# Four-layer diffusion trunk on eight cores: new step orders in the differential attention, the Hyena mixer, the MLP and the front of the grouped-query attention

**Profiler page.** How to read it: one execution, slowest core, us unless ns; L and a number is a source line. 1 busy time by engine, 2 the same in 40 slices (tenths; PEclk the granted TensorE clock), 3 DMA queues, 4 the chain that set the end, 5 groups by cost and what they waited for, 6 DMA issues and landing times.

```text
span 3596.1 us, 50687 instructions; the slowest of 8 cores (3568.8 to 3596.1 us)
## 1 busy us (share of the span) xinstructions
PE 3152.9 (88%) x18244; PEld 1493.3 (42%) x18244; DVE 1773.6 (49%) x3014; ACT 1285.2 (36%) x1954; POOL 305.6 (8%) x399
## 2 busy tenths in 40 slices
PE   8996687668999989989997688899997898989997
PEld 2432344443444433344443222344443554644443
DVE  5552554445444433445345654453354656575338
ACT  4443234563122525641123568640232112124030
POOL 0000000000000100000000000000001332410000
PEclk9998899889999999999998899999998999999999
DMA  8868231006563775455645231184632111226131
GB/s 208 147 129 159 52 59 24 13 1 99 90 94 62 144 118 88 86 92 94 92 73 99 36 48 24 14 133 66 107 73 61 42 31 35 61 46 117 24 60 70
DMA packets 246648, 276.19 MB, mean 77 GB/s; under 512 B 14850, under 2 KB 224291, under 8 KB 246404
## 3 DMA queue, kind: packets, MB, share of 16 engines
q0 software_dynamic: 183600, 195.47, 35.8%
q1 hardware_dynamic: 62804, 77.48, 7.5%
HBM read 437.91 MB, written 26.28 MB: 129 GB/s over the span
## 4 chain that ended last, share of the span: by engine, by line
PE 71%; DVE 9%; ACT 8%; issue 6%; DMA 5%; SPq 0%; DVEq 0%; POOL 0%; ACTq 0%; POOLq 0%
PE psall L778 19%; PE psall L794 18%; PE psall L581 4%; PE psall L1999 4%; ACT PT L2343 4%; PE psall L1351 3%; PE psall L1033 3%; PE psall L1374 3%; PE psall L2092 2%; PE psall L1986 2%; PE psall L2133 2%; PE psall L1014 2%; PE psall L2151 2%; DMA tab<-na_tab 1%; ACT hT L609 1%
## 5 line engine op out<-in xcount | busy, mean ns | idle before, releaser
L778 PE MATMUL psall<-hT,ring 128*128 128x512 bf16 x3072 | 672.9, 381 | 28.4 <-ACT hT L609 28.4
L794 PE MATMUL psall<-ring,uT 128*128 128x512 bf16 x3072 | 668.3, 379 | 0.1
L2343 ACT ACTIVATE PT<-psall 128x1024 bf16<-128x1024 f32 (+4 forms) x480 | 457.5, 1012 | 220.8 <-PE psall L2092 133.8
L830 ACT ACTIVATE r<-psall 128x512 f32<-128x512 f32 x384 | 229.4, 600 | 764.7 <-PE psall L778 637.8
L778 PEld LDWEIGHTS psall<-hT,ring 128*128 128x128 bf16 x3072 | 300.8, 98 | 392.3 <-issue 37.2
L794 PEld LDWEIGHTS psall<-ring,uT 128*128 128x128 bf16 x3072 | 298.6, 98 | 361.5 <-issue 4.5
L664 DVE TENSOR_TENSOR psall<-psall,gate_bc 128x512 f32<-128x512 f32 x288 | 195.3, 694 | 455.2 <-PE psall L794 384.0
L872 DVE TENSOR_TENSOR uT<-r 128x512 bf16<-128x512 f32 x352 | 238.8, 690 | 361.5 <-ACT r L830 361.5
L1999 PE MATMUL psall<-ring,hT 128*128 128x512 bf16 x1056 | 267.3, 406 | 34.9 <-DVE rtB L2493 18.2
L2092 PE MATMUL psall<-qT,kT 64*128 64x512 bf16 (+4 forms) x896 | 175.8, 389 | 31.3 <-ACT PT L2343 24.2
L1585 DVE TENSOR_TENSOR t<-psall,Ht 128x512 f32<-128x512 f32 x192 | 122.6, 685 | 107.5 <-PE psall L1351 77.6
(11 more groups left out here) (216 smaller groups left out, 3864.9 us busy)
## 6 DMA issues: line engine op xcount, KB each, us to landing
ring<-mlp_w POOLq DMA_DIRECT2D x64, 1024.0 KB, 11.4
ring<-ada_w POOLq DMA_DIRECT2D x36, 1024.0 KB, 11.7
ring<-da_w_qkv POOLq DMA_DIRECT2D x14, 1024.0 KB, 14.1
ring<-na_w_qkv POOLq DMA_DIRECT2D x14, 1024.0 KB, 14.2
ada_ring<-ada_w POOLq DMA_DIRECT2D x12, 1024.0 KB, 12.5
tab<-na_tab POOLq DMA_DIRECT2D x16, 768.0 KB, 8.3
Ht<-Hscr SPq DMA_DIRECT2D x96, 128.0 KB
Hscr<-hst SPq DMA_DIRECT2D x80, 128.0 KB
```

The lines of the kernel that those rows point to most:

```text
L778: m = pe.matmul(k.ps[:, b, :], lhsT=slot[:, kc, mb * 128:(mb + 1) * 128], rhs=k.hT[:, kc, tb * 512:(tb + 1) * 512], start=(kc == 0), stop= ...
L794: m = pe.matmul(k.ps[:, b, :], lhsT=k.uT[:, kq * 8 + kc, t * 128:(t + 1) * 128], rhs=slot[:, kc, :], start=(kq == 0 and kc == 0), stop=(kq ...
L830: act.activation(k.r32[:, r % 4, :], k.ps[:, b, :], AF.Relu).then_inc(*k.act_did.up("r", i, r))
L2343: act.activation(a.PT[:, pt_slot(run, n), :, 0:width], k.ps[:, p:p + 2, 0:width], AF.Exp, scale=0.125).then_inc(*k.act_did.up("P", i, run, n))
```

**Starting point.**

- time, median of 3 runs: 3628.89 us (3617.76 to 3993.29)
- the profiled execution's own time: 3597.09 us
- its span, slowest of 8 cores: 3596.1 us (the fastest 3568.8)
- TensorE matmul busy: 3152.9 us, 88% of the span
- VectorE busy: 1773.6 us, 49%
- ScalarE busy: 1285.2 us, 36%
- GpSimd busy: 305.6 us, 8%
- TensorE on the chain that ended last: 71%
- mean granted TensorE clock, by core: 0.942 to 0.945

**Computes.**

```python
for i in range(4):        # mixers: differential, neighbourhood, grouped-query attention, Hyena
    mod_p, mod_s = split(silu(c_ctx) @ ada_w[i] + ada_b[i]), split(silu(c) @ ada_w[i] + ada_b[i])
    hp, hs = modulate(xp, *mod_p[:2]), modulate(xs, *mod_s[:2])
    # differential: P1 and P2 from the two halves of q and k, (P1 - lam * P2) @ v, RMS norm of the heads
    # neighbourhood: 8 x 16 window with a relative bias, plus the cached context keys
    # grouped-query: RMS norm of q and k, rotary on latent tokens, 16 query heads on 4 key heads
    # Hyena: z = part0; twice: z = part[o+1] * (long_conv(z, H[o]) + z * filter_bias[o])
    op, os_, *new_keys_values = mixer[i](hp, hs)      # ends in @ w_o
    xp = layer_norm(a * xp + mod_p[2] * op); xs = layer_norm(a * xs + mod_s[2] * os_)
    fp = square(relu(modulate(xp, *mod_p[3:5]) @ w1[i])) @ w2[i]          # fs likewise
    xp = layer_norm(a * xp + mod_p[5] * fp); xs = layer_norm(a * xs + mod_s[5] * fs)
return xp, xs, and the context keys and values of the three attentions
```

**Change tried.** Only the order of steps, the placing of buffers and the order of small loads change; the matmuls are the same.

- MLP: in the first half, the first hidden chunk of the third token block ("u", 0, 2) comes after both blocks of the second chunk instead of directly behind the transposes ("tr") that make its input. VectorE's affine steps are placed differently.
- Differential attention gets a plan of its own: the scaling of a finished head ("unit") and its transpose ("oT") stand at fixed places, and fills stand at chosen key pieces. SyncE's rotary tables, gate and norm rows are loaded inside the context core instead of ahead of the plan.
- Grouped-query attention: context projections run in one chain with lag 4, the latent block's query projections fill the context core, and the output steps of the context tiles stand between the key-value projections. The staging tile of the new keys and values has 4 places instead of 2.
- Hyena: the input projections that stood between the long convolutions become guests inside them, each split into "in", "mid", "fin" and "end"; the first output tiles run inside the last convolution, and the gate rows load there.

```diff
-            a.stg = sbuf(k, "stg", [128, 2, 512], F32)
+            a.stg = sbuf(k, "stg", [128, 4, 512], F32)
...
 def mlp_order(i, half):
 
-    order = [("u", 0, 0), ("u", 0, 1), ("tr",), ("u", 0, 2), ("u", 1, 0), ("u", 1, 1), ("u", 1, 2), ("ada", 0),
-             ("u", 2, 0), ("u", 2, 1), ("u", 2, 2), ("ada", 1), ("u", 3, 0), ("u", 3, 1), ("u", 3, 2)]
+    if half == 0:
+        order = [("u", 0, 0), ("u", 0, 1), ("tr",), ("u", 1, 0), ("u", 1, 1), ("u", 0, 2), ("u", 1, 2), ("ada", 0)]
+    else:
+        order = [("u", 0, 0), ("u", 0, 1), ("u", 0, 2), ("u", 1, 0), ("u", 1, 1), ("u", 1, 2), ("ada", 0)]
+    order += [("u", 2, 0), ("u", 2, 1), ("u", 2, 2), ("ada", 1), ("u", 3, 0), ("u", 3, 1), ("u", 3, 2)]
     return [o for o in order if (o[0] != "ada" or i < DEPTH - 1) and (o[0] != "tr" or half == 0)]
...
-                    for t in ((4,), (6, 8), (10,))[c - 1]:
+                    for t in (((0, 4), (2, 6), (8, 10)) if i in (0, 3) else ((4,), (6, 8), (10,)))[c - 1]:
                         vec_affine(k, hs_in, (t, t + 1))
...
             if half == 1:
                 vec_stats(k, key, hs, p)
+                if i == 1 and p in (2, 4):
+                    vec_affine(k, hs, (p - 2, p - 1))
...
+HY_BLOCKS = ((0, 0), (0, 1), (1, 0), (1, 1), (0, 2), (0, 3), (1, 2), (1, 3))
+
+
+GUESTS = {
+    (0, 0): ((0, 0, (2,), "l"), (0, 0, (3,), "l"), (1, 0, (2,), "l"), (1, 0, (3,), "l")),
+    (0, 1): ((2, 0, (0, 1), "c"), (2, 0, (0,), "l"), (2, 0, (1,), "l"), (0, 1, (0, 1), "c")),
+    (1, 0): ((2, 0, (2, 3), "c"), (2, 0, (2,), "l"), (2, 0, (3,), "l"), (0, 1, (0,), "l")),
...
-    plan = [("in", 0, 0, ch, "c") for ch in range(4)] + [("carry",)] + [("in", 0, 0, ch, "l") for ch in range(4)]
-    plan += chunks(1, 0, (0, 1, 2, 3))
-    for d in range(2):
-        plan += block(0, 2 * d) + [("aff", 4 * d)] + chunks(2, d, (0, 1)) + block(0, 2 * d + 1) + [("aff", 4 * d + 2)] + chunks(2, d, (2, 3))
-        plan += block(1, 2 * d) + ([("aff", 8)] + chunks(0, 1, (0, 1, 2, 3)) if d == 0 else [])
-        plan += block(1, 2 * d + 1) + ([("aff", 10)] + chunks(1, 1, (0, 1, 2, 3)) if d == 0 else [])
+
...
+    plan = [("in", 0, 0, ch, "c") for ch in range(4)] + [("in", 1, 0, ch, "c") for ch in range(2)]
+    plan += [("mid", 0, 0, ch, "c") for ch in range(4)] + [("fin", 0, 0, ch, "c") for ch in range(2)]
+    plan += [("tr", 0), ("tr", 1), ("tr", 2), ("tr", 3), ("hT", 0), ("hT", 1)]
+    plan += [("fin", 0, 0, ch, "c") for ch in (2, 3)] + [("end", 0, 0, ch, "c") for ch in range(4)]
+    plan += [("mid", 1, 0, 0, "c"), ("fin", 1, 0, 0, "c"), ("hT", 2), ("hT", 3), ("end", 1, 0, 0, "c"), ("mid", 1, 0, 1, "c"), ("fin", 1, 0, 1, "c"), ("end", 1, 0, 1, "c")]
+    plan += [("in", 1, 0, 2, "c"), ("mid", 1, 0, 2, "c"), ("in", 1, 0, 3, "c"), ("mid", 1, 0, 3, "c")]
+    plan += [("fin", 1, 0, 2, "c"), ("end", 1, 0, 2, "c"), ("fin", 1, 0, 3, "c"), ("end", 1, 0, 3, "c")]
+    for part, ch in ((0, 0), (0, 1), (1, 0), (1, 1)):
+        plan += [(op, part, 0, ch, "l") for op in ("in", "mid", "fin", "end")]
+    for g in range(3):
+        plan += tokens(0, 0, g)
+    plan += [("F", 0, 0, 0)] + guest(0, 0, 0) + [("F", 0, 0, 1)]
+    for n, (o, cb) in enumerate(HY_BLOCKS):
+        plan += [("I", o, cb, 0)] + guest(o, cb, 1, ("F", o, cb, 2))
+        for u in range(1, 9):
+            plan += [("F", o, cb, u + 2)]
+            if u == 8 and (o, cb) in GUESTS and n > 0 and n < 7:
+                plan += [("aff", 2 * n - 2), ("aff", 2 * n - 1)]
+            plan += [("I", o, cb, u)]
+            if u == 7:
+                plan += [("E", o, cb, "c")]
+        last = n == len(HY_BLOCKS) - 1
+        after = None if last else HY_BLOCKS[n + 1]
+        if last:
+            plan += [("out", 0), ("og", 0)]
+        plan += guest(o, cb, 2) + [("F", o, cb, 11), ("I", o, cb, 9)]
+        if last:
+            plan += [("I", o, cb, 10), ("out", 1), ("og", 1), ("I", o, cb, 11), ("E", o, cb, "l")]
+        else:
+            plan += tokens(*after, 0) + tokens(*after, 1) + [("I", o, cb, 10)] + guest(o, cb, 3, *tokens(*after, 2))
+            plan += [("I", o, cb, 11), ("E", o, cb, "l"), ("F", *after, 0)] + guest(*after, 0) + [("F", *after, 1)]
...
             n_h += 1
+            if (o, cb) == HY_BLOCKS[-1] and u == 8:
+                for side in ("c", "l"):
+                    sp.wait_ge(*k.vec_did.at("in", 2, 1, 3, side))
+                    sp.wait_ge(*k.act_did.at("in", 2, 1, 3, side))
+                sp_gate(k, 3, 0, (0,))
+            if (o, cb) == HY_BLOCKS[-1] and u == 10:
+                sp_gate(k, 3, 0, (1,))
     sp_lnbc(k, 3, 0)
-    for side in ("c", "l"):
-        sp.wait_ge(*k.vec_did.at("in", 2, 1, 3, side))
-        sp.wait_ge(*k.act_did.at("in", 2, 1, 3, side))
...
-def rooted(items):
+def rooted(items, lag=2):
 
     out = []
-    for m, item in enumerate(items):
-        out.append(item)
-        if m >= 1:
+    for m in range(len(items) + lag):
+        if m < len(items):
+            out.append(items[m])
+        if 1 <= m <= len(items):
             out.append(("rs",) + items[m - 1][1:])
-        if m >= 2:
-            out.append(("turn",) + items[m - 2][1:])
-    out.append(("turn",) + items[-2][1:])
-    out.append(("rs",) + items[-1][1:])
-    out.append(("turn",) + items[-1][1:])
+        if m >= lag:
+            out.append(("turn",) + items[m - lag][1:])
     return out
...
+def gq_front(carry):
+
+
+    ctx, lat, b1 = range(4), range(4, 12), (4, 5, 6, 7)
+    first = rooted([("pt", "ckv", 0, t) for t in ctx] + [("pt", "cq", hf, t) for hf in range(2) for t in ctx], 4)
+    at = first.index(("pt", "cq", 0, 1))
+    first[at:at] = carry
+    cut = first.index(("turn", "cq", 0, 3)) + 1
+    ahead = rooted([("pt", "q", hf, t) for hf in range(2) for t in b1] + [("pt", "kv", 0, t) for t in lat])
+    split = ahead.index(("pt", "kv", 0, 4))
+    fills = joined({1: first[cut:] + [("tables",)]}, over_steps(ahead[:split], 1, 7))
+    outs = [[("o", t, hf)] + ([("st", t // 2)] if (t % 2, hf) == (1, 1) else []) for t in ctx for hf in range(2)]
+    rest = []
+    for item in ahead[split:]:
+        rest.append(item)
+        if item[0] == "pt" and item[3] > 4:
+            rest += outs.pop(0)
+    for o in outs:
+        rest += o
+    return first[:cut], fills, [("cturn", m) for m in range(2)] + rest
+
...
+def da_context_core(fill):
+
+    plan = [("S", "c", 0)]
+    for s in range(8):
+        plan.append(("S", "c", 2 * s + 1))
+        if s > 1:
+            plan.append(("oT", "c", s - 2))
+        plan += fill[s][0] + [("AV", "c", 2 * s)]
+        if s > 0:
+            plan.append(("unit", "c", s - 1))
+        if s < 7:
+            plan.append(("S", "c", 2 * s + 2))
+        plan += fill[s][1] + [("AV", "c", 2 * s + 1), ("fin", "c", s)]
+    return plan
+
+
+def da_latent_core(fill):
+
+
+    plan, issued = [], 0
+    for n in range(160):
+        s, at = n // 10, n % 10
+        while issued < 160 and issued <= n + 2:
+            plan.append(("S", "l", issued))
+            issued += 1
+        if at == 0:
+            plan += fill.get((s, -1), [])
+            if issued < 160:
+                plan.append(("S", "l", issued))
+                issued += 1
+        plan.append(("AV", "l", n))
+        if at == 9:
+            plan.append(("fin", "l", s))
+        elif s > 0 and at in (3, 4):
+            plan.append(("unit" if at == 3 else "oT", "l", s - 1))
+        if at < 9:
+            plan += fill.get((s, at), [])
+    return plan
+
+
+def da_plan():
+    ctx, b1, b2 = (0, 1, 2, 3), (4, 5, 6, 7), (8, 9, 10, 11)
+    lat = b1 + b2
+    pt = lambda what, hf, tiles: [("pt", what, hf, t) for t in tiles]
+    turn = lambda item: ("turn",) + item[1:]
+    plan = [("pf", "qc", c, 0) for c in range(4)]
+    plan += turned(pt("ck", 0, ctx) + pt("ck", 1, ctx)) + pt("cv", 0, ctx) + [("lam",)]
+    cv, q1 = pt("cv", 1, ctx), pt("q", 0, b1)
+    qc = lambda c: [("pf", "qc", c, 0)]
+    plan.append(("G", "core"))
+    plan += da_context_core([(cv[0:1], []), (cv[1:2], []), (cv[2:3], qc(4)), (cv[3:4], []), (qc(5), q1[0:1]),
+                             ([turn(q1[0])] + qc(6), q1[1:2]), ([turn(q1[1])] + qc(7), q1[2:3]), ([turn(q1[2])], q1[3:4])])
+    plan += [("G", "all"), ("oT", "c", 6), turn(q1[3])] + [("cturn", m) for m in range(4)]
+    k1 = pt("k", 1, lat)
+    rest = turned(pt("k", 0, lat) + pt("q", 1, b1))
+    plan += rest[:2] + [("unit", "c", 7)] + rest[2:5] + [("oT", "c", 7)] + rest[5:]
+    for p in range(2):
+        for t in (2 * p, 2 * p + 1):
+            plan += [("o", t, 0), ("o", t, 1)]
+        plan.append(("st", p))
+    v0 = pt("v", 0, lat)
+    plan += [("vones",)] + v0[:4] + [("rstd", 0), ("xn", 0), ("xn", 1)] + v0[4:] + [("rstd", 1), ("xn", 2), ("xn", 3)]
+    plan += pt("v", 1, lat) + turned(k1[:2])
+    fill = {}
+    for s in range(3):
+        a, b = k1[2 + 2 * s], k1[3 + 2 * s]
+        fill[s, -1], fill[s, 3], fill[s, 5], fill[s, 8] = [a], [turn(a)], [b], [turn(b)]
+    for m, a in enumerate(pt("q", 0, b2)):
```

(135 more changed lines are left out.)

182 lines of the change are left out of this document (66 added, 116 removed), and 4 rows, old and new, of the table GUESTS.

**Effect.** The kernel now needs 5.7% less time.

The change makes the kernel faster: ratio 0.943 to the kernel before, 95% interval 0.9395 to 0.9464. The profiled execution took 3420.72 us by its own time, and the three executions in the ratio took 3411.3 to 3420.7 us, where the kernel before took 3617.8 to 3628.9 us. The medians, 3746.24 us against 3627.53 us, don't show this, since three of the four executions behind the first had one die at a lower clock, and the ratio is of the others alone.

What follows compares the result with a forecast made beforehand. The prediction took TensorE, held up by the order of steps, to bound the kernel. Gains of 45, 25, 30 and 25 us, together 125 us off 3628.9, gave about 3504; it predicted 3505 us, 8 times in 10 between 3440 and 3575.

Steps and rivals of the forecast that it cites:

- What bounds the kernel: Whole kernel: TensorE bounds it but is held up by order in the changing phases; only idle time and lost clock can be won.
- the four terms of the forecast: Gains of 45 us in differential attention, 25 in the MLP, 30 in the grouped-query front, 25 in Hyena; together 125 us.
- The clock as a term of its own: Clock lost around TensorE's idle time was named as winnable, at granted clocks of 0.82 and 0.88, with no gain of its own.
- Differential attention, 45 us forecast: Differential attention: 45 us won of 162.6 us idle; value steps wait 35.7 us for VectorE's copies that finish a head.
- The stores behind SyncE's small loads: One projection waits 21.9 us for a staging copy, behind stores SyncE reaches only after its small loads, which now come later.
- MLP, 25 us forecast: MLP, four layers: 25 us won of the third token block's 28.4 us input wait, as other matmuls now stand in between.
- Grouped-query front, 30 us forecast: Front of the grouped-query stage: 30 us won of TensorE's 69.8 us idle.
- The forecast's doubt: Grouped-query front: VectorE is busy for 114 of 182 us, so its chains can't be hidden fully.
- Hyena, 25 us forecast: Hyena: 25 us won of 47.6 us idle in its middle and of the idle time at its two ends.
- The counter-case of the forecast: Guests and outputs delay VectorE's products and gates; new waits of about 150 us eat the gain, ending near 3655 us.
- The starting point: The forecast took its 125 us sum off 3628.9 us, giving about 3504 us.

**Why the prediction was wrong: right waits, three terms too small, one too large, no term for the clock.**

The forecast was 3505 us (3440 to 3575), faster. The kernel came out faster by 5.7% (0.943, 0.9395 to 0.9464), and the profiled execution took 3420.7 us. The direction was right; the gain was 186 us by the phases of the two traces where the sum said 125. **The main cause of the gain is the order of the fills in the latent core of the differential attention, 69 of the 186 us.** The order of steps in the front of the grouped-query attention (38.8 us) and in the MLPs (33.7 us) comes behind it, each read by putting it back alone. Fills are the projections, transposes and output steps that stand between the score and value steps of the attention core. Putting their old order back in the changed kernel took 69.1 us of the gain away (the phase went from 457.0 to 526.1 us), and it did so nearly alike (525.1 us) with the eight value projections left outside the core. With those projections inside, one at a time, but the new order of all other fills kept, the phase took 461.6 us. The old order brought with it one more difference, the transpose of a finished head two key pieces later; no run parts it from the fills.

- **What bounds the kernel.** That TensorE is held up by order in the phases that change, and that only idle time and clock can be won, was right. Its idle time between matmuls fell from 418 to 278 us (medians of the cores, summed by phase), 141 us where the four terms of the forecast add up to 125. That these are near each other is in part luck: the terms missed by +27 us in the differential attention, +3 in the MLPs, about +9 in the grouped-query attention and -22 in Hyena.
- **The clock as a term of its own was left out.** The forecast named the clock lost around the waits as something to be won, and put it at nothing. TensorE's busy time with the same matmuls fell by 45 us (on the six cores that have all matmul records in both traces, from 3154.0 to 3108.8 us in the median), while its time at half clock fell from 410 to 199 us (medians of the cores). This is the larger part of the 61 us between the 125 us of the sum and the 186 us of the traces.
- **Differential attention, 45 us forecast, 94.4 measured.** This is the step that failed. The forecast took 45 of 162.6 us of idle time, as a share, and did not look at what stood in VectorE's queue during the waits. At the longest wait an output step's gate and addition, 2.46 us of statistics and 4.93 us of affine steps stood ahead of the 2.65 us of reciprocals and copies that end a head, and TensorE waited 11.0 us. With the affine steps moved to the MLP and the other fills one by one between key pieces, 1.8 us is the most. With the affine steps moved but the old order otherwise, the waits of this kind were 29.6 us in all and 6.2 us at most, so the order does more than the moving. These waits are a part of it only: they went from 35.7 to 11.4 us, and much of the other idle time that went lay before the fills' own transposes and output steps (waits of 17.5, 7.6 and 6.8 us in the latent core of before). Idle time of the phase fell by 72 us; the 22 us that are left are clock. The cores' busy time inside half-clock stretches fell from 101 to 47 us in this phase, and half of that is 27 us; their busy time as a whole fell by 23.5 us.
- **The stores behind SyncE's small loads.** The forecast had a projection wait for a staging copy behind stores that SyncE reaches only after its small loads. Right in what had to move: the 21.9 us wait went to 2.1 us. With the load order alone put into the kernel before, the phase gained 14.0 us. But with it SyncE reached the first store only 4.6 us sooner in the phase (core 1); the larger part was how long the store took to land, under 9 us instead of about 17 once the loads were out of its way. The 21.9 us were the wait of the slowest core, whose front took 51.9 us where the median core's took 44.8.
- **MLP, 25 us forecast, 33.5 measured.** The wait for the third block's input went as forecast, 28.4 to 1.9 us. Of the 7 us beyond the wait 5.3 are busy time of TensorE, the clock behind the wait. With the old MLP order put back alone, 33.7 us came back.
- **Grouped-query front, 30 us forecast, 53.4 measured in the phase.** Idle time in the front, from the first projection to the latent core, went from 62.6 us of 172 to 29.0 of 123 (slowest cores). Idle time is 39.5 of the 53.4 us of the phase, and busy time at a higher clock 13.6. With the order of steps put back the phase lost 38.8 us, with two staging places and the early loads put back 9.1 us. The forecast's doubt, VectorE busy for 114 of 182 us, was no bound: up to the start of the latent core VectorE went from 104 busy of 172 us to 93 of 123.
- **Hyena, 25 us forecast, 7.5 measured.** This term was too large, and even the 7.5 us are not clear of the difference between executions: with the old Hyena plan the phase took 545.2, 541.8 and 538.2 us in three kernels, with the new one 536.6 to 543.4 us in five. Waits for gates and inputs (gT and zT, 20.6, 12.6, 7.2 and 5.5 us) went to under 10 us in all, but waits for VectorE's products rose from 12.1 to 42.0 us and those for GpSimd's sums from 2.2 to 10.5 us. TensorE's time not busy went from 78.1 to 74.9 us in the median. The counter-case of the forecast, guests that delay the products, fits here and here alone. No run isolates it; this rests on the traces.
- **The starting point.** The sum was taken off 3628.9 us, the median, while the rows came from an execution of 3597.1 us. Taken off that, the same 125 us give 3472 us, still above what was measured. The measured times themselves, 3617.8 to 3628.9 us against 3411.3 to 3420.7 us, are some 207 us apart, 20 us more than the two traces; that part is the difference between executions of the kernel before and stays unexplained.

**What to carry to other kernels.**

When an engine waits for another's copy, list what stands ahead of that copy in its in-order queue before sizing the gain. In the longest wait here the list added up to the wait, and setting the long items (gate, addition, statistics) one each between short pieces, with the affine steps moved out, took the waits of this kind from 35.7 to 11.4 us. Give the clock a term of its own wherever waits go: here it was 45 of 186 us. Fills in an attention core cost by where they bunch; eight more projections, spread, cost 4.6 us here. Guests inside Hyena's convolutions, whose pace VectorE sets in part, mostly changed the name of the wait.

**What was not expected of the hardware.**

A wait costs a little more than itself. In the MLP of the kernel before TensorE idles ahead of the third block, and the next matmuls start at half clock: 7 of them started about 427 ns apart instead of 216 ns, and they took 2.9 us instead of 1.5 us, 1.4 us more. The wait of 6.7 us and these 1.4 us make 8.1 of the 8.3 us by which the phase is shorter in the changed kernel. TensorE's timeline of that place, slowest core:

```profile
850.82 1.28 PE L594 MATMUL psall<-ident_sb,xnb 128*128 128x128 bf16 x20
858.82 1.44 PE L778 MATMUL psall<-hT,ring 128*128 128x512 bf16 x3 [6.72 <-ACT hT L609]
```

The record of half clock there runs for 6.8 us, from 854.8 us on, but over half of it lies in the wait, where it costs nothing. The Trainium skill, "TensorE: Matmul & The Clock Gate", section "HAM oscillation — how this bites in real kernels", takes half of the throttled time as its price. By that the 6.8 us would cost 3.4 us, an estimate from the page's figure. Measured were 1.4 us, half of the 2.8 us of the record in which TensorE works, so here the half holds for that part. Over the whole span the records at half clock fell from 411 to 231 us on the slowest cores.
